# Moving a generated convolution filter forward and into fewer accumulation banks, in a two-block transformer kernel

## The chip, the cores and the metric

The kernel runs on one core of one Trainium2 chip. A core has TensorE (matrix products), VectorE and ScalarE (elementwise work), GpSimd, and SyncE, which issues the transfers here. Each engine works through its own queue in order, and semaphores tie the queues together. Matrix products go to eight accumulation banks of 512 float32 columns, and VectorE or ScalarE take the results out of them. The metric is the device time of one launch in microseconds, the median over runs.

## The reference

Two blocks, each of depth 2, on one sequence of 512 tokens of width 1024. The first block is not touched here. The second has a context of 256 tokens beside the sequence, and does the same layer once for the context and twice for the sequence:

```
px = (rmsnorm(x, g) * (1 + sc1) + sh1) @ w_in
q = rope2d(rmsnorm(px[q], g_q)); k = rope2d(rmsnorm(px[k], g_k)); v = px[v]
attn = blocked_attention(q, concat(kc, k), concat(vc, v))
four = real(fft2(px[f])) @ w_fourier
h = sin(fr1 * (z @ w1 + b1)); h = sin(fr2 * (h @ w2 + b2)); h = h @ w3
two = concat(h_fwd * decay, 0, reversed(h_bwd * decay))
filt = two / sum(abs(two))
hy = x0 * (irfft(rfft(x1 * v) * rfft(filt)) + bias)
x = x + ga1 * rmsnorm(concat(attn, four, hy) @ w_out, g_post)
x = x + ga2 * rmsnorm(conv_ffn(x, w_up, w_c, w_down), g_post_ffn)
```

The filter `filt` depends on no token: it is made from the layer's parameters alone. Fourier transforms are products with cosine and sine tables.

## The kernel before

`run2(is_ctx, l)` holds one layer of the second block, once per engine. It runs first for the context (`n` = 256 columns, `B` = 2 blocks of 128), then twice for the sequence (`n` = 512, `B` = 4); below these are the context pass and the wide layers. Each opens with the input projection: 14 products, "slots" 0 to 13, of a 1024x128 weight with the activations. Every product is done in three parts of 8 matmuls (high weight by high activation, high by low, low by high), so 24 matmuls for a slot. The first two slots are done together (`product_pair`), the rest one by one (`product3`), into banks 0 and 1 in turn. For each slot ScalarE rounds the weight to its high part (`w_high`, L1472), and VectorE and GpSimd subtract that from the weight, half each, for the low part (`w_low`, L1947 and L2274). The high and low parts have two buffers each, so `w_high(j + 2)` waits until slot j is done. Weights come from a ring of four slots that SyncE fills.

Other work is written between the slots by hand, in a table `between` for each engine: the steps listed under j come after slot j on TensorE, and after `w_high(j + 2)` or `w_low(j + 2)` on ScalarE and VectorE. These steps are:

- the filter: `filter_layer(0)` (TensorE), `filter_arg(0)` (VectorE, eight dependent instructions, L1964 to L1971), `filter_sin(0)` (ScalarE), the same three for layer 1, `filter_out` (TensorE, one product of 512 columns for each block), `filter_decay` (VectorE: one multiplication for each block, L1976, and two sums of 256 columns for each, L1979 and L1980), `filter_abs` (VectorE, one reduction over all blocks, L1985), `filter_norm` (TensorE, two products of one column, L944), `filter_inv` (VectorE), and `spectrum(f)` with `spec_copy(f)`;
- the heads: `head_square`, `head_sum`, `head_rstd`, `head_norm` and `head_turn` of the key and four query groups, in order;
- `values2`, which transposes the values, and `fourier_in`, which does the transform along channels.

The filter's sine needs another ScalarE table than the logarithm and exponential that the heads need; after `filter_sin(1)` the table of those is loaded by hand (L1509).

After slot 13 come the transform along tokens (slots 14 and 15, L1002 and L1003), taken out of banks 0 and 1 by `take(14)` (ScalarE) and `take(15)` (VectorE), and then attention in pairs of heads: `scores(p)` (L1026), the row maximum (VectorE, L2050), the exponential (ScalarE, L1533), the scaling by the row sum, `probs_t` (L1045) and `values_p` (L1056). `scores(p)` waits for the exponentials of pair p - 1. The product with the Fourier weight, `fourier_out` (slots 16 and 17, L1066), stands between `scores(0)` and `scores(1)`.

The filter's output uses banks 4 to 7, `values2` bank 4, `filter_norm` bank 5, the spectra banks 6 and 7, `fourier_in` banks 4 to 7.

Of the kernel before, what the change touches and what calls it, by code (L numbers as in the profile page):

```python
# [100 lines left out]
def counts2(blocks, queries_ctx):  # L101
# [6 lines left out]
        hn_squared=5, hn_summed=5, hn_normed=5, turn_ready=5, hn_turned=5, v2_ready=1, v2_copied=1,  # L108
# [66 lines left out]
def build(nc, x_in, ctx_in, pos, w1, mla_w, p1, consts, consts2, cond, wmod, modp, w2, p2, tables, tabs_c, rope2, out):  # L175
    with ExitStack() as ctx:
# [116 lines left out]
        def view2(is_ctx):  # L293

            n = LC if is_ctx else T
            def cut(t, count, base=0):
# [9 lines left out]
                ZT=big[0:33, 26 * n:27 * n], HABS=big[:, 26 * n:26 * n + 256], H12=big[0:64, 27 * n:28 * n],  # L306
# [10 lines left out]
                VNEW=VCS[:, 0:LC] if is_ctx else VALL[:, LC:LC + T], W=LC if is_ctx else LC + T,  # L317
# [203 lines left out]
        def _(pe):  # L521
# [332 lines left out]
            def run2(is_ctx, l):  # L854
# [50 lines left out]
                def head_turn(i):  # L905

                    pe.wait_ge(*at2("hn_normed", i + 1))
                    if i:
                        pe.wait_ge(*at2("hn_turned", i))
# [49 lines left out]
                def values2():  # L959

                    pe.wait_ge(*at2("flt_decayed", B))
                    pe.wait_ge(*at2("acc2_0_free", 1))
                    pe.sem_inc(waits_passed, 1)
                    for b in range(B):
                        mm = pe.transpose(ps[4][:, b * P:(b + 1) * P], PX2[0][:, b * P:(b + 1) * P], ident)
                    mm.then_inc(sm2["v2_ready"], 1)

                def fourier_in():
# [3 lines left out]
                    pe.wait_ge(*at2("v2_copied", 1))  # L972
                    pe.wait_ge(*at2("flt_inv", 1))
                    pe.wait_ge(*at2("spec_copied", B))
                    for b in range(B):
                        bank = ps[4 + b]
                        for i in range(2):
# [1492 lines left out]
```

## Time and profile before

| | |
|---|---|
| median of 3 runs | 2467.8 us (2467.61 to 2470.11) |
| the profiled execution | 2470.11 us, span 2468.3 us |
| mean granted TensorE clock | 0.988 of full speed |
| TensorE busy | 2334.3 us, 95% of the span |
| VectorE, ScalarE, GpSimd busy | 1619.0, 1016.0, 705.9 us |
| projection stage, context pass | 748.9 to 803.9 us |
| projection stage, first wide layer | 1123.3 to 1222.0 us |
| projection stage, second wide layer | from 1805.7 us |

Times inside the profile count from the start of its span. The profiled execution's own time is 1.8 us above its span, and 2.3 us above the median. A row of a timeline gives start, duration, engine, line and operation, and in square brackets how long the engine had been idle and what released it. Several like instructions may be merged to one row.

### The profile page before, as it was taken

To read this page: it belongs to the slowest core of one execution; us is meant where nothing else is said; L and a number is where in the kernel's file an instruction comes from. 1 tells how busy PE (TensorE), PEld (TensorE's weight loads), DVE (VectorE), ACT (ScalarE), POOL (GpSimd) and SP (SyncE) were. 2 spreads that over 40 slices of the span, in tenths; PEclk is the share of its full clock that TensorE was granted. 3 is DMA by queue.
4 is the path that set the end of the run, shared out by engine and by line. 5 is a ranking of instruction groups with operands and counts; after the bars stand their busy time and mean duration, and the time that the engine had idled before them with its cause. 6 is when DMAs were issued, how large, how long until landed. Compare 5 with 4: busy or idle time off the path is not lost.

```text
span 2468.3 us, 35168 instructions
## 1 busy us (share of the span) xinstructions
PE 2334.3 (95%) x12018; PEld 1821.8 (74%) x12018; DVE 1619.0 (66%) x2702; ACT 1016.0 (41%) x1662; POOL 705.9 (29%) x438
## 2 busy tenths in 40 slices
PE   8999889999878899989999999999999999999998
PEld 5767566776568689967766788888677667888886
DVE  7776578765587577546484576776565854776665
ACT  4344523345534466544262444442242524444421
POOL 3211033211143356632101333334221013333342
PEclk9999999999999999999999999999999999999999
DMA  5421224412144145543110234446422102344464
GB/s 209 168 73 62 76 103 153 166 45 69 60 158 128 64 143 184 174 151 112 69 52 1 94 136 153 144 143 238 170 104 77 52 1 94 136 143 138 145 232 143
DMA packets 81104, 293.98 MB, mean 119 GB/s; under 512 B 9009, under 2 KB 10450, under 8 KB 79028
## 3 DMA queue, kind: packets, MB, share of 16 engines
q1 hardware_dynamic: 80948, 292.03, 34.6%
q8 instruction: 82, 1.34, 0.2%
q14 instruction: 74, 0.61, 0.1%
HBM read 289.90 MB, written 2.10 MB: 118 GB/s over the span
## 4 chain that ended last, share of the span: by engine, by line
PE 52%; DVE 2%; issue 1%; ACT 1%; DVEq 0%; ACTq 0%
PE banks L1147 6%; PE banks L1149 6%; PE banks L1143 6%; PE banks L1172 3%; PE banks L1166 3%; PE banks L1165 3%; PE banks L874 3%; PE banks L875 3%; PE banks L879 3%; PE banks L1026 2%; PE banks L1045 2%; PE banks L1056 2%; PE banks L896 1%; PE banks L891 1%; PE banks L892 1%
## 5 line engine op out<-in xcount | busy, mean ns | idle before, releaser
L1472 ACT ACTIVATE wh_t<-ring 128x1024 fp32r<-128x1024 f32 x264 | 279.0, 1058 | 496.6 <-PE banks L1149 297.9
L1947 DVE TENSOR_TENSOR wl_t<-ring,wh_t 128x512 fp32r<-128x512 f32 x264 | 202.7, 769 | 286.5 <-ACT wh_t L1472 281.8
L2274 POOL TENSOR_TENSOR wl_t<-ring,wh_t 128x512 fp32r<-128x512 f32 x132 | 223.5, 1696 | 513.3 <-ACT wh_t L1472 491.9
L2312 POOL TENSOR_TENSOR wl_t<-ring,wh_t 128x512 fp32r<-128x512 f32 x132 | 236.5, 1792 | 419.9 <-ACT wh_t L1472 419.8
L2241 POOL TENSOR_TENSOR wl_t<-ring,wh_t 128x512 fp32r<-128x512 f32 x72 | 122.8, 1708 | 470.0 <-ACT wh_t L1230 454.1
L1149 PE MATMUL banks<-xl_t,wh_t 128*128 128x512 f32 (+1 forms) x960 | 203.0, 354 | 0.0
L1147 PE MATMUL banks<-xh_t,wl_t 128*128 128x512 f32 (+1 forms) x960 | 203.0, 354 | 0.0
L1143 PE MATMUL banks<-xh_t,wh_t 128*128 128x512 f32 (+1 forms) x960 | 203.0, 354 | 0.0
L1165 PE MATMUL banks<-gh_t,wh_t 128*128 128x512 f32 (+1 forms) x528 | 180.6, 354 | 1.0 <-ACT wh_t L1472 1.0
L1166 PE MATMUL banks<-gl_t,wh_t 128*128 128x512 f32 (+1 forms) x528 | 180.3, 354 | 0.0
L1149 PEld LDWEIGHTS banks<-xl_t,wh_t 128*128 128x128 f32 x960 | 161.4, 189 | 25.0
L1143 PEld LDWEIGHTS banks<-xh_t,wh_t 128*128 128x128 f32 x960 | 161.4, 189 | 24.9
L1147 PEld LDWEIGHTS banks<-xh_t,wl_t 128*128 128x128 f32 x960 | 161.4, 189 | 24.9
L874 PE MATMUL banks<-xh_t,wh_t 128*128 128x512 f32 (+1 forms) x480 | 173.6, 374 | 0.8 <-ACT wh_t L1472 0.8
L875 PE MATMUL banks<-xl_t,wh_t 128*128 128x512 f32 (+1 forms) x480 | 164.0, 354 | 0.0
L1670 DVE CUSTOM_DVE_ANT_0 banks<-m_t 128x1024 f32<-128x1024 f32 x96 | 158.0, 1646 | 1.7
L2169 DVE CUSTOM_DVE_ANT_0 m_t<-m_t 128x1024 f32<-128x1024 f32 x96 | 151.7, 1580 | 8.3 <-DMA m_t<-wmod_d 7.1
L553 PE MATMUL banks<-xh_t,wh_t 128*128 128x512 f32 x320 | 127.9, 400 | 5.9 <-DVE y_t L1885 5.0
L554 PE MATMUL banks<-xl_t,wh_t 128*128 128x512 f32 x320 | 124.7, 390 | 0.0
L1172 PE MATMUL banks<-gh_t,wl_t 128*128 128x512 f32 (+1 forms) x528 | 114.7, 354 | 0.2 <-POOL wl_t L2274 0.2
L1165 PEld LDWEIGHTS banks<-gh_t,wh_t 128*128 128x128 f32 x528 | 99.8, 189 | 15.2 <-ACT wh_t L1472 1.2
L1166 PEld LDWEIGHTS banks<-gl_t,wh_t 128*128 128x128 f32 x528 | 99.8, 189 | 13.7
(376 smaller groups left out, 4658.2 us busy)
## 6 DMA issues: line engine op xcount, KB each, us to landing
ring<-w_d SPq DMA_DIRECT2D x338, 512.0 KB, 4.0
m_t<-wmod_d SPq DMA_DIRECT2D x160, 512.0 KB, 3.5
qh_t<-tables_d SPq DMA_DIRECT2D x6, 1024.0 KB, 4.7
m_t<-tables_d SPq DMA_DIRECT2D x6, 1024.0 KB, 7.0
par<-p_d SPq DMA_DIRECT2D x4, 696.0 KB, 5.5
x_t<-x_in_d SPq DMA_DIRECT2D x4, 512.0 KB, 7.1
big<-tables_d SPq DMA_DIRECT2D x2, 1024.0 KB
out_d<-x_t SPq DMA_DIRECT2D x4, 512.0 KB, 2.8
```

Source lines behind the costliest of these rows:

```text
L874: pe.matmul(dst, hi[:, k * P:(k + 1) * P], xh[k], start=k == 0, stop=False)
L875: pe.matmul(dst, hi[:, k * P:(k + 1) * P], xl[k], start=False, stop=False)
L1143: pe.matmul(dst, hi[:, k * P:(k + 1) * P], xh[k], start=k == 0, stop=False)
L1147: pe.matmul(dst, lo[:, k * P:(k + 1) * P], xh[k], start=False, stop=False)
L1149: mm = pe.matmul(dst, hi[:, k * P:(k + 1) * P], xl[k], start=False, stop=k == KD - 1)
L1165: pe.matmul(dst, hi[:, o:o + P], v["GH"][k + u], start=k + u == 0, stop=False)
L1166: pe.matmul(dst, hi[:, o:o + P], v["GL"][k + u], start=False, stop=False)
L1172: mm = pe.matmul(dst, lo[:, o:o + P], v["GH"][k + u], start=False, stop=k + u == FK - 1)
L1472: nc.scalar.activation(WH[j % 2], slot2(j), ACT.Copy).then_inc(sm2["w2_hi"], 1)
L1947: nc.vector.tensor_tensor(WL[j % 2][:, 512:1024], slot2(j)[:, 512:1024], WH[j % 2][:, 512:1024].bitcast(F32), ALU.subtract).then_inc(sm2[" ...
L2274: pool.tensor_tensor(WL[j % 2][:, 0:512], slot2(j)[:, 0:512], WH[j % 2][:, 0:512].bitcast(F32), ALU.subtract).then_inc(sm2["w2_lo_a"], 1)
L2312: pool.tensor_tensor(WL[q % 2][:, 0:512], slot2(24 + q)[:, 0:512], WH[q % 2][:, 0:512].bitcast(F32), ALU.subtract).then_inc(sm2["w2_lo_a"], 1)
```

## The change

Five edits, all in `run2`.

1. The filter steps move forward between the slots, and the head turns with them. `filter_layer(1)` goes from after slot 3 to after slot 2 on TensorE, `filter_out` from 5 to 3, `filter_norm` from 9 to 4, the spectra from 7 to 10 to 5 to 8. On VectorE `filter_arg(0)` goes from 1 to 0 and `filter_arg(1)` from 3 to 1, `filter_decay` from 5 to 2, `four_copy` from 11 to 10. On ScalarE `filter_sin(0)` goes from 1 to 0, `filter_sin(1)` with the table load from 3 to 1.
2. The filter's output uses banks 4 and 5 in turn, so that the product of block b waits for the multiplication of block b - 2. `values2` is cut into blocks over banks 4 and 5 in the same way, and `fourier_in` uses banks 6 and 7 in turn.
3. The absolute values are taken by one ScalarE instruction over the whole filter (new `filter_abs`, in place), where VectorE had one reduction. The sum over the blocks moves to `filter_norm`, which now does 8 products of one column for each of its two columns in a wide layer (4 in the context pass), where it did one.
4. `filter_norm` writes bank 3, and `head_turn(0)` waits for `filter_inv`.
5. `fourier_out` and its two takes move ahead of `scores(0)`.

```diff
 def filter_out():                                   # TensorE
     pe.wait_ge(*at2("flt_sin", 2))
     for b in range(B):
-        pe.matmul(ps[4 + b][:], v["H12"][:, b * P:(b + 1) * P], par2[0:64, P_W3:P_W3 + 512],
+        if b >= 2:
+            pe.wait_ge(*at2("flt_decayed", b - 1))
+        pe.matmul(ps[4 + b % 2][:], v["H12"][:, b * P:(b + 1) * P], par2[0:64, P_W3:P_W3 + 512],
                   start=True, stop=True).then_inc(sm2["flt_h"], 1)
 def filter_norm():                                  # TensorE
     pe.wait_ge(*at2("flt_abs", 1))
     for i in range(2):
-        mm = pe.matmul(ps[5][:, i:i + 1], v["HABS"][:, i * P:(i + 1) * P], ones[:, 0:1], start=True, stop=True)
+        for b in range(B):
+            for d in range(2):
+                mm = pe.matmul(ps[3][:, i:i + 1], v["HF"][b][:, d * 256 + i * P:d * 256 + (i + 1) * P], ones[:, 0:1],
+                               start=b + d == 0, stop=b == B - 1 and d == 1)
     mm.then_inc(sm2["flt_norm"], 1)
 def values2():                                      # TensorE
-    pe.wait_ge(*at2("flt_decayed", B))
-    pe.wait_ge(*at2("acc2_0_free", 1))
-    pe.sem_inc(waits_passed, 1)
     for b in range(B):
-        mm = pe.transpose(ps[4][:, b * P:(b + 1) * P], PX2[0][:, b * P:(b + 1) * P], ident)
-    mm.then_inc(sm2["v2_ready"], 1)
+        pe.wait_ge(*at2("v2_copied", b - 1)) if b >= 2 else pe.wait_ge(*at2("flt_decayed", B))
+        pe.wait_ge(*at2("acc2_0_free", 1))
+        pe.sem_inc(waits_passed, 1)
+        pe.transpose(ps[4 + b % 2][:, 0:P], PX2[0][:, b * P:(b + 1) * P], ident).then_inc(sm2["v2_ready"], 1)
-between = {1: [lambda: filter_layer(0)], 3: [lambda: filter_layer(1), lambda: head_sum(0)],
-           5: [filter_out, lambda: head_sum(1)], 6: [values2, lambda: head_sum(2)],
-           7: [lambda: spectrum(0), lambda: head_sum(3)],
-           8: [lambda: spectrum(1), lambda: head_turn(0), lambda: head_sum(4)],
-           9: ([lambda: spectrum(2)] if B > 2 else []) + [filter_norm, lambda: head_turn(1)],
-           10: ([lambda: spectrum(3)] if B > 2 else []) + [lambda: head_turn(2)],
-           11: [fourier_in, lambda: head_turn(3)], 12: [lambda: head_turn(4)]}
+between = {1: [lambda: filter_layer(0)], 2: [lambda: filter_layer(1)], 3: [filter_out, lambda: head_sum(0)],
+           4: [filter_norm], 5: [lambda: spectrum(0), lambda: head_turn(0), lambda: head_sum(1)],
+           6: [lambda: spectrum(1), values2, lambda: head_sum(2)],
+           7: ([lambda: spectrum(2)] if B > 2 else []) + [lambda: head_turn(1), lambda: head_sum(3)],
+           8: ([lambda: spectrum(3)] if B > 2 else []) + [lambda: head_turn(2), lambda: head_sum(4)],
+           9: [lambda: head_turn(3)], 10: [lambda: head_turn(4)], 11: [fourier_in]}
...
+pe.wait_ge(*at2("acc2_0_free", 8))                  # fourier_out, now ahead of the loop over pairs
+pe.wait_ge(*at2("acc2_1_free", 8))
...
 for p in range(pairs + 2):
     if p < pairs:
         scores(p)
-    if p == 0:
-        fourier_out()
+def filter_abs():                                   # ScalarE
+    act.wait_ge(*at2("flt_sums", 1))
+    nc.scalar.activation(big[:, 14 * n:14 * n + 512 * B], big[:, 14 * n:14 * n + 512 * B], ACT.Abs).then_inc(sm2["flt_abs"], 1)
-between = {1: [lambda: filter_sin(0)], 2: [lambda: head_square(0)],
-           3: [lambda: filter_sin(1), lambda: nc.scalar.preload_act_table_set(LNEXP), lambda: head_square(1)],
-           4: [lambda: head_square(2), lambda: head_rstd(0)], 5: [lambda: head_square(3), lambda: head_rstd(1)],
-           6: [lambda: head_square(4), lambda: head_rstd(2)],
-           7: [lambda: spec_copy(0), lambda: head_rstd(3)], 8: [lambda: spec_copy(1), lambda: head_rstd(4)],
-           9: [lambda: spec_copy(2)] if B > 2 else [], 10: [lambda: spec_copy(3)] if B > 2 else []}
+between = {0: [lambda: filter_sin(0)], 1: [lambda: filter_sin(1), lambda: nc.scalar.preload_act_table_set(LNEXP), lambda: head_square(0)],
+           2: [lambda: head_square(1), filter_abs, lambda: head_rstd(0)], 3: [lambda: head_square(2)],
+           4: [lambda: spec_copy(0), lambda: head_square(3), lambda: head_rstd(1)],
+           5: [lambda: spec_copy(1), lambda: head_square(4), lambda: head_rstd(2)],
+           6: ([lambda: spec_copy(2)] if B > 2 else []) + [lambda: head_rstd(3)],
+           7: ([lambda: spec_copy(3)] if B > 2 else []) + [lambda: head_rstd(4)]}
-between = {1: [lambda: filter_arg(0)], 3: [lambda: filter_arg(1)], 4: [lambda: head_norm(0)],      # VectorE
-           5: [filter_decay, lambda: head_norm(1)], 6: [values2, lambda: head_norm(2)],
-           7: [filter_abs, lambda: head_norm(3)], 8: [lambda: head_turn(0), lambda: head_norm(4)],
-           9: [filter_inv, lambda: head_turn(1)], 10: [lambda: head_turn(2)], 11: [four_copy, lambda: head_turn(3)],
-           12: [lambda: head_turn(4)]}
+between = {0: [lambda: filter_arg(0)], 1: [lambda: filter_arg(1)], 2: [filter_decay, lambda: head_norm(0)],
+           3: [filter_inv], 4: [lambda: head_turn(0), lambda: head_norm(1)],
+           5: [values2, lambda: head_norm(2)], 6: [lambda: head_turn(1), lambda: head_norm(3)],
+           7: [lambda: head_turn(2), lambda: head_norm(4)],
+           8: [lambda: head_turn(3)], 9: [lambda: head_turn(4)], 10: [four_copy]}
```

## Rows read from the trace of the kernel before

**Rows 1.** The page: its span and TensorE's busy time.
```profile
span 2468.3 us, 35168 instructions
...
PE 2334.3 (95%) x12018; PEld 1821.8 (74%) x12018; DVE 1619.0 (66%) x2702; ACT 1016.0 (41%) x1662; POOL 705.9 (29%) x438
```
**Rows 2.** Windows over the projection stages: length, busy time of each engine, clock.
```profile
core 0: us, PE busy (x) PEld busy (x) DVE busy (x) ACT busy (x) POOL busy (x), PEclk, DMA share, GB/s
1123.30:1222.00 98.70, 98.70 (x410) 75.76 (x410) 56.07 (x83) 32.56 (x43) 20.45 (x13) 1.00 0.25 86
...
748.90:803.90 55.00, 48.97 (x347) 44.84 (x347) 43.20 (x75) 26.05 (x42) 19.68 (x13) 1.00 0.41 125
```
**Rows 3.** Chain that ended last, first wide layer: start, duration, engine, line.
```profile
1128.19 1.81 PE banks L879 x8
...
1133.63 1.81 PE banks L879 x8
...
1148.40 3.63 PE banks L937 x8
...
1189.24 0.34 PE banks L944 x4
```
**Rows 4.** Timeline of ScalarE and VectorE, first wide layer, slots 1 to 3.
```profile
1125.41 0.80 DVE L1964 TENSOR_SCALAR big<-banks,par 64x512 f32<-64x512 f32 x1
...
1130.47 0.63 ACT L1497 ACTIVATE big<-big 64x512 f32<-64x512 f32 x1 [4.75 <-DVE big L1971]
...
1142.88 1.28 ACT L1509 ACT_TABLE_LOAD   x1
1144.18 0.63 ACT L1486 ACTIVATE prob_t<-big 128x512 f32<-128x512 f32 x1
1144.72 0.58 ACT L1446 ACTIVATE big<-banks 128x512 f32<-128x512 f32 x1
1145.19 1.05 ACT L1472 ACTIVATE wh_t<-ring 128x1024 fp32r<-128x1024 f32 x1
```
**Rows 5.** Timeline of VectorE, first wide layer: `filter_decay`.
```profile
1150.14 2.62 DVE L1976 TENSOR_TENSOR big<-banks,big 128x512 f32<-128x512 f32 x4
...
1155.15 0.42 DVE L1980 TENSOR_TENSOR big<-big 128x256 f32<-128x256 f32 x1
```
**Rows 6.** Timeline of all engines, first wide layer, start of attention.
```profile
1235.75 0.69 DVE L1956 COPY big<-banks 128x512 f32<-128x512 f32 x1 [8.91 <-PE banks L1003]
...
1237.13 3.70 PE L1066 MATMUL banks<-big,par 128*128 128x512 f32 x8
...
1239.90 0.20 ACT L1533 ACTIVATION_READ_ACCUMULATOR prob_t<-banks,st_t 128x1 f32 x1
...
1240.76 1.56 PE L1026 MATMUL banks<-kh_t,big 64*128 64x512 f32 x8
...
1245.28 1.56 PE L1026 MATMUL banks<-kh_t,big 64*128 64x512 f32 x8 [1.49 <-ACT prob_t L1533]
```
**Rows 7.** Timeline of the context pass, projection stage and start of attention.
```profile
751.71 0.53 DVE L1964 TENSOR_SCALAR big<-banks,par 64x256 f32<-64x256 f32 x1
...
755.43 0.42 ACT L1497 ACTIVATE big<-big 64x256 f32<-64x256 f32 x1 [3.83 <-DVE big L1971]
...
756.00 0.61 PE L932 MATMUL banks<-big,par 64*64 64x256 f32 x2 [0.51 <-ACT big L1497]
...
800.53 0.67 PE L911 MATMUL banks<-big,cst 128*128 128x256 f32 x2 [0.91 <-DVE big L2007]
...
810.51 0.70 PE L1026 MATMUL banks<-vd_t,big 64*128 64x256 f32 x4
```
**Rows 8.** Timeline of TensorE, first block: two waits and their lengths.
```profile
263.29 0.49 PE L732 MATMUL banks<-big 64*128 64x128 f32 x4 [2.58 <-DVE sp_even L1846]
...
329.99 0.50 PE L553 MATMUL banks<-xh_t,wh_t 128*128 128x512 f32 x1 [2.04 <-DVE y_t L1885]
```
**Rows 9.** Windows behind those two waits.
```profile
264.00:268.00 4.00, 4.00 (x14) 3.21 (x14) 4.00 (x7) 3.07 (x7) 1.51 (x1) 0.57 0.39 131
...
330.00:334.00 4.00, 4.00 (x18) 3.31 (x19) 3.96 (x4) 0.51 (x1) 3.84 (x3) 1.00 0.44 142
```

More of the change, by code:

```diff
@@ L107, in counts2 @@
         xs2=16, xl2=16, acc2=80, acc2_0_free=40, acc2_1_free=40, down_used=20,
-        hn_squared=5, hn_summed=5, hn_normed=5, turn_ready=5, hn_turned=5, v2_ready=1, v2_copied=1,
+        hn_squared=5, hn_summed=5, hn_normed=5, turn_ready=5, hn_turned=5, v2_ready=blocks, v2_copied=blocks,
         flt_in=2, flt_arg=2, flt_sin=2, flt_h=blocks, flt_decayed=blocks, flt_sums=1, flt_abs=1, flt_norm=1,
@@ L907, in head_turn @@
                     pe.wait_ge(*at2("hn_normed", i + 1))
-                    if i:
+                    if i == 0:
+                        pe.wait_ge(*at2("flt_inv", 1))
+                    else:
                         pe.wait_ge(*at2("hn_turned", i))
@@ L971, in fourier_in @@
                     pe.wait_ge(*at2("acc2_1_free", 4))
-                    pe.wait_ge(*at2("v2_copied", 1))
-                    pe.wait_ge(*at2("flt_inv", 1))
-                    pe.wait_ge(*at2("spec_copied", B))
                     for b in range(B):
-                        bank = ps[4 + b]
+                        bank = ps[6 + b % 2]
+                        pe.wait_ge(*at2("four_copied", b - 1)) if b >= 2 else pe.wait_ge(*at2("spec_copied", B))
                         for i in range(2):
@@ L1004, in run2 @@
                     mm.then_inc(sm2["acc2"], 1)
+                pe.wait_ge(*at2("acc2_0_free", 8))
+                pe.wait_ge(*at2("acc2_1_free", 8))
+                for i in range(2):
+                    dst = acc(16 + i)
+                    for k in range(2):
+                        mm = pe.matmul(dst, par2[:, NP2 + k * 256 + i * P:NP2 + k * 256 + (i + 1) * P], PX2[6 + k], start=k == 0, stop=k == 1)
+                    mm.then_inc(sm2["acc2"], 1)
                 KB = v["W"] // P
@@ L1057, in values_p @@
                     mm.then_inc(sm2["o2"], 1)
-                def fourier_out():
-                    pe.wait_ge(*at2("acc2_0_free", 8))
-                    pe.wait_ge(*at2("acc2_1_free", 8))
-                    for i in range(2):
-                        dst = acc(16 + i)
-                        for k in range(2):
-                            mm = pe.matmul(dst, par2[:, NP2 + k * 256 + i * P:NP2 + k * 256 + (i + 1) * P], PX2[6 + k], start=k == 0, stop=k == 1)
-                        mm.then_inc(sm2["acc2"], 1)
                 for p in range(pairs + 2):
@@ L1524, in run2 @@
                 take(14, v["PX"][6])
+                take(16, v["Y"][4])
                 for p in range(len(tiles) // 2 + 1):
@@ L1534, in run2 @@
                                                  bias=st_t[:, 32 + i:33 + i], accum_out=st_t[:, 64 + i:65 + i]).then_inc(sm2["pe2"], 1)
-                    if p == 0:
-                        take(16, v["Y"][4])
                     if p >= 1:
@@ L1981, in filter_decay @@
                     ins.then_inc(sm2["flt_sums"], 1)
[L1983 to L1986 removed]
                 def filter_inv():
                     dve.wait_ge(*at2("flt_norm", 1))
[L1991 removed]
+                    link(nc.vector.tensor_scalar(ninv[:], ps[3][:, 0:2], float(n), None, ALU.mult))
                     nc.vector.reciprocal(ninv[:], ninv[:]).then_inc(sm2["flt_inv"], 1)
@@ L2009, in values2 @@
                 def values2():
-                    dve.wait_ge(*at2("v2_ready", 1))
-                    nc.vector.tensor_copy(v["VNEW"], ps[4][:, 0:n]).then_inc(sm2["v2_copied"], 1)
+                    for b in range(B):
+                        dve.wait_ge(*at2("v2_ready", b + 1))
+                        nc.vector.tensor_copy(v["V"][v["V0"] + b], ps[4 + b % 2][:, 0:P]).then_inc(sm2["v2_copied"], 1)
                 def four_copy():
@@ L2042, in run2 @@
                 take(15, v["PX"][7])
+                take(17, v["Y"][5])
                 pairs = len(tiles) // 2
@@ L2082, in run2 @@
                         probs(2 * p + 1)
-                    if p == 0:
-                        take(17, v["Y"][5])
                     if 0 <= p - 2 < pairs:
```

14 lines of the change are left out of this document (5 added, 9 removed).

## The prediction

> **What bounds the kernel now.** I read the page first: TensorE is busy for 2334.3 of 2468.3 us, so the question in every stage is whether TensorE waits there [rows 1]. The windows over the stages that the change touches say it plainly. In the projection of the first wide layer TensorE is busy for all 98.70 us; in the same stage of the context pass for 48.97 of 55.00, so it waits 6.03 us there, at six places, the first 0.51 us and the last 0.91 us [rows 2, 7]. The chain that ended last runs through TensorE in the wide stage, with no other engine in it; slots lie end to end at 1133.63 - 1128.19 = 5.44 us [rows 3]. So the wide stages have no wait that could be removed. All that moving work can do there is to leave the stage full or to put holes in it, and every matmul added lengthens it. Last I read the timelines of ScalarE and VectorE around the filter, since their queues are what the change reorders [rows 4 to 6].
>
> **The filter chain against the slots (edit 1), one wide layer.** I count from the end of the first two slots, 1123.3 us in the trace, and walk the three queues in their new order with the old durations. A 512-column VectorE instruction takes 0.69 us, about 0.6 back to back [rows 6].
>
> `filter_layer(0)` ends at 1.0. `filter_arg(0)` takes 5.0 us (first instruction at 1125.41, the sine that follows at 1130.47), the sine 0.63 [rows 4]: 1.1 + 5.0 + 0.7 = 6.8. TensorE ends slot 2 at 1.0 + 5.44 = 6.4 and now wants the sine for `filter_layer(1)`, which once stood a slot later. It starts at 6.9: **wait 0.45**.
>
> It ends at 7.9, slot 3 runs to 13.3. `w_high(3)` is now behind the first sine, and comes at 6.7 to 7.7, in time. VectorE does `take(1)` and `w_low(3)` until 8.5 and `filter_arg(1)` until 13.5; the sine ends at 14.2. `filter_out` starts at 14.3: **wait 1.0**.
>
> Behind the sine on ScalarE stand the table load 1.28, `head_square(0)` 0.6, `take(2)` 0.5, and only then `w_high(4)` 1.0 [rows 4]: it ends at 17.6. VectorE has `w_low(4)` ahead of `filter_decay`, so it ends that at 18.3 and the first multiplication, 2.62 / 4 = 0.65 us [rows 5], at 18.95. Before, nobody waited for this, since each block had a bank. Now the product of block 2 needs block 0's bank (edit 2). A block's product is 3.63 / 4 = 0.91 us [rows 3], so two are done at 16.15, and the third starts at 19.05: **wait 2.9**. Fewer banks turn the late `w_high(4)` into a hole.
>
> From there on the queues just fit. `filter_out` ends at 20.9, `head_sum(0)` at 21.7, slot 4 at 27.1. VectorE ends its multiplications at 21.6 and the eight sums, 1155.15 + 0.42 - 1150.14 - 2.62 = 2.8 us [rows 5], at 24.4. `filter_abs` on ScalarE is not in the trace. By two rows, 1.05 us for 1024 columns and 0.63 for 512, it costs 0.82 ns for each further column, so 1.05 + 0.84 = 1.9 us for 2048 [rows 4]: until 26.3, 0.8 us ahead of `filter_norm`. Behind it wait `head_rstd(0)` (1.4 us) and `w_high(5)`, until 28.75; slot 5 wants it at 29.8. Cover is 1.0 us; anything beyond that comes out as a wait. What VectorE saves by not doing the reduction is worth nothing, as TensorE never waited for it. Later slots have several us of room.
>
> **`filter_norm` (edit 3).** It had 2 products, 4 matmul instructions, 0.34 us [rows 3], so 0.085 us for an instruction. Now 16 products, 32 instructions: 2.7 us, **+2.35** in a wide layer, +1.0 in the context pass. All of it is on TensorE. Against the old row nothing less is likely, since each still loads its own 128x128 weights; three times as much would need each to be alone.
> The Trainium skill (TensorE: Matmul & The Clock Gate, LDWEIGHTS) gives a weight load as its columns over 1.2 per ns, 107 ns for 128 columns. By it 32 would take 3.4 us, 0.7 us more for a wide layer; the row has less, and the measurement decides.
>
> **`values2` in blocks.** The last two transposes each wait for a copy: an estimated 0.2 us twice, **+0.4**; between 0 and 1.3 (two whole 512-column copies). `fourier_in` over two banks: 0.9 us for each block's products against a 0.65 us copy, covered, 0. Transfers: the cosine and sine tables of the next step are issued some slots earlier; nobody waits for them now, so 0.
>
> **`fourier_out` ahead of `scores(0)` (edit 5), one wide layer.** Now TensorE ends slot 15 at 1235.7, runs `scores(0)` (1.49 us) and then `fourier_out` until 1240.76, when `scores(1)` starts [rows 6]. The exponentials that `scores(1)` needs end at 1239.90 + 0.20 = 1240.10, 3.0 us behind `scores(0)`: `fourier_out` hides them. After the change TensorE must first wait for `take(15)` (0.69 us from 1235.75, so 0.8), runs `fourier_out` 3.63 and `scores(0)` 1.49, and has nothing to do for 3.0 us. `scores(1)` starts 8.9 us after slot 15, not 5.05: **+3.85**. It isn't caught up: TensorE already idles 1.49 us before `scores(2)` [rows 6], and that hole stays.
>
> **The clock.** After a wait of 2.58 us the granted clock was 0.57 over the next 4 us, thus mostly the lower of its two levels, 1.2 instead of 2.4 GHz; after a wait of 2.04 us it stayed at 1.00 [rows 8, 9]. The holes of 2.9 and 3.0 us are both longer. The first costs 4 x 0.43 = **1.7** us, as slot 4 is all TensorE. Of the second only `scores(1)` is certainly on the path; it doubles: **1.5**. Bounds: 0 and 1.7 each.
>
> **Context pass.** `filter_arg(0)` and signals take 755.43 - 751.71 = 3.7 us [rows 7], against a slot of about 2.9 (an estimate: half of 5.44 and a little). The same walk gives waits of 1.8 for `filter_layer(1)`, 1.9 for `filter_out`, 1.6 for `filter_norm` (the absolute values are late here), and 2.3 in four small ones: 7.6 in place of the 6.0 it has. With `filter_norm` +1.0: **+2.7**; bounds -5.0 (every wait gone) and +8.7 (all new ones on top). The start of attention, with half the columns: **+2.2**, between 0 and the 3.85 of a wide layer. Together +4.9.
>
> **Sum.** A wide layer: 0.45 + 1.0 + 2.9 + 1.7 + 2.35 + 0.4 + 3.85 + 1.5 = 14.15; two of them 28.3; with the context pass 33.2. The profiled execution took 2470.1 us, so 2503.3; it lies 2.3 above the median of the runs, which puts the median at 2501.0 us.
>
> **Rivals.**
> - The clock stays up: the holes lie behind busy stretches. For it: the wait of 2.04 us left it at 1.00; against: 2.58 us did not. 6.4 us less: 2494.6.
> - ScalarE's absolute value makes it late: it changes the table set. Then two loads of 1.28 us [rows 4] stand before `w_high(5)`, 2.56 against 1.0 of cover and 0.4 more for `filter_norm`: about 1.4 in each wide layer and 2.6 in the context pass, 5.4 together: 2506.4. No row shows this function. The Trainium skill (ScalarE: Activation LUTs, Table sets: the hidden batching unit) says that cheap functions such as copy, identity and absolute value come with every set, so no load; by it this rival falls.
> - The front fits: `w_high(4)` isn't late, because the queues move on faster than I walk them. Then only `filter_norm`, `values2`, attention and its clock remain, 8.1 in each wide layer and 3.2 in the context pass, 19.4: 2487. Against it: the chain of 5.0 and 0.7 us is longer than a slot of 5.44 already.
> - Not slower: the context pass loses its 6.0 us of waits, since the head turns at which it waited come earlier, and this pays for `filter_norm` in all three passes, 5.7. That decides only if the wide stages stay full and attention has its hole covered by something: 2467.5. The reordered queues speak for the first half; nothing in the rows for the rest, since two orderings alone, `take(15)` and the exponentials, already cost 3.85 twice.
>
> **Chances.** The forecast 0.60, the clock stays up 0.15, late absolute value 0.10, the front fits 0.10, not slower 0.05. The time is that of the first, 2501. To leave out no more than 2 in 10 the range goes from 2485 (front fits, and a little less) to 2512 (late absolute value and 5 us more of waits in the context pass). A measurement of this kernel tells about 0.2% (5 us) from no change. Slower by more 0.95, within it 0.03, faster 0.02.
>
> **What would show it.** In a wide layer after the change: a wait of about 3 us inside `filter_out`, before its third block, released by VectorE's multiplication; waits near 0.5 and 1 us before `filter_layer(1)` and `filter_out`; 32 one-column matmuls in about 2.7 us; a wait of about 3 us before `scores(1)` released by the exponential, and 0.8 before `fourier_out`; the clock at 0.5 behind the two long ones. The projection stage of a wide layer grows from 98.7 to about 107.5 us. Wrong it would be if VectorE got to `filter_decay` before the second block was done, or if pairs of heads behind `scores(1)` ran faster than now.

## The result, and the profile after

| | before | after |
|---|---|---|
| median of the runs | 2467.98 us (4 runs, 2467.61 to 2470.11) | 2509.4 us (4 runs, 2506.66 to 2512.61) |
| profiled execution | 2470.1 us, span 2468.3 | 2509.16 us, span 2507.4 |
| ratio | | 1.0167, 95% interval 1.0149 to 1.0184 |

The change made the kernel 41 us slower by the medians, 39.1 us by the two profiled spans; the forecast was 33. The page of after, against [rows 1]:

```profile
span 2507.4 us, 35322 instructions
...
PE 2359.0 (94%) x12086; PEld 1837.5 (73%) x12086; DVE 1613.6 (64%) x2706; ACT 1019.9 (41%) x1665; POOL 704.7 (28%) x438
```

TensorE has 68 more matmul records and is busy 24.7 us longer, and it idles 14 us more. To see where, I cut both traces at the same instructions of TensorE: the filter's first product (L930, in before L928), the first product of slot 14 (L1002 in both), and `scores(1)` (L1035, in before L1026).

| piece | before | after | difference | forecast |
|---|---|---|---|---|
| ahead of it | 748.88 | 748.89 | 0 | 0 |
| context pass, projection | 55.03 | 58.24 | +3.21 | +2.7 |
| context pass, slot 14 to `scores(1)` | 6.60 | 8.87 | +2.27 | +2.2 |
| from there to the first wide layer | 312.74 | 317.40 | +4.66 | 0 |
| wide layer 0, projection | 98.57 | 109.51 | +10.94 | +8.8 |
| wide layer 0, slot 14 to `scores(1)` | 18.94 | 22.84 | +3.90 | +5.35 |
| between the wide layers | 564.94 | 564.50 | -0.44 | 0 |
| wide layer 1, both pieces | 117.55 | 132.11 | +14.56 | +14.15 |
| behind it | 545.05 | 545.04 | 0 | 0 |

Windows over the projection of the first wide layer and of the context pass in after, which answer to [rows 2] (columns as there):

```profile
1133.40:1242.91 109.51, 105.98 (x437) 79.87 (x437) 55.67 (x85) 33.86 (x44) 19.00 (x13) 0.97 0.23 77
```
```profile
748.89:807.13 58.24, 53.72 (x359) 49.00 (x359) 37.79 (x75) 26.91 (x43) 20.78 (x13) 0.94 0.38 118
```

The wide stage was full and now has 3.53 us of idle time and a clock under 1.00. The context stage waits less than before, 4.52 us instead of 6.03, and is longer all the same; its clock is 0.94. TensorE's timeline in the front of the wide stage of after:

```profile
1147.27 1.98 PE L941 MATMUL banks<-par,big 64*128 64x512 f32 x4 [0.44 <-ACT big L1494]
1151.97 3.78 PE L941 MATMUL banks<-par,big 64*128 64x512 f32 x4 [2.72 <-DVE big L1976]
1155.68 2.07 PE L903 MATMUL banks<-prob_t,cst 128*128 128x512 f32 x2
...
1161.74 1.98 PE L879 MATMUL banks<-xh_t,wl_t 128*128 128x512 f32 x8
1163.55 3.63 PE L950 MATMUL banks<-cst,big 128*128 128x1 f32 x32
```

The second row is the hole, between block 1 and block 2 of `filter_out`; its four instructions then take 3.78 us where the first four took 1.98. The windows behind it (length, TensorE busy, granted clock, DMA) say why:

```profile
1149.20:1152.00 2.80, 0.08 (x2) 0.98 0.00 0
1152.00:1154.00 2.00, 2.00 (x3) 0.50 0.24 18
1154.00:1156.00 2.00, 2.00 (x4) 0.50 0.67 244
1156.00:1158.00 2.00, 2.00 (x4) 0.50 0.00 0
1158.00:1159.00 1.00, 1.00 (x4) 0.64 0.00 0
1159.00:1162.00 3.00, 3.00 (x15) 1.00 0.00 0
```

The granted clock is given as a share of 2.4 GHz: three whole windows are at 0.50, the lower level of 1.2 GHz. The third product waits for VectorE's first multiplication with the decay, which stands behind `w_low(4)` and so behind `w_high(4)`. ScalarE's timeline shows what makes `w_high(4)` late, and further down the absolute values:

```profile
1146.59 0.63 ACT L1494 ACTIVATE big<-big 64x512 f32<-64x512 f32 x1 [5.70 <-DVE big L1971]
1147.23 1.28 ACT L1509 ACT_TABLE_LOAD   x1
1148.53 0.63 ACT L1483 ACTIVATE prob_t<-big 128x512 f32<-128x512 f32 x1
1149.06 0.58 ACT L1443 ACTIVATE big<-banks 128x512 f32<-128x512 f32 x1
1149.54 1.05 ACT L1469 ACTIVATE wh_t<-ring 128x1024 fp32r<-128x1024 f32 x1
...
1159.31 1.92 ACT L1498 ACTIVATE big<-big 128x2048 f32<-128x2048 f32 x1 [8.21 <-DVE big L1980]
```

The four pieces of work between the sine and the end of `w_high(4)` are those of [rows 4], and no table load stands before the absolute values. At the start of attention, against [rows 6]:

```profile
1257.64 3.67 PE L1012 MATMUL banks<-big,par 128*128 128x512 f32 x8 [0.83 <-issue]
1261.24 1.56 PE L1035 MATMUL banks<-kh_t,big 64*128 64x512 f32 x8
1265.75 1.56 PE L1035 MATMUL banks<-kh_t,big 64*128 64x512 f32 x8 [2.95 <-ACT prob_t L1535]
```
```profile
1265.80:1269.80 4.00, 2.97 (x20) 1.00 0.05 18
```

`fourier_out` waits 0.83 us for its input, then `scores(1)` waits 2.95 us for the exponentials, and behind that the clock is at 1.00.

### The profile page after: what moved, and what is told of

Read it like the earlier page. It is cut to its first block, busy times and chain, and to the rows that moved or that the text cites. A ratio compares the mean times of both kernels' runs of the same rounds, so it can differ in the third digit from the quotient of the medians.

```text
span 2507.4 us, 35322 instructions
## 1 busy us (share of the span) xinstructions
PE 2359.0 (94%) x12086; PEld 1837.5 (73%) x12086; DVE 1613.6 (64%) x2706; ACT 1019.9 (41%) x1665; POOL 704.7 (28%) x438
## 4 chain that ended last, share of the span: by engine, by line
PE 51%; DVE 2%; issue 1%; ACT 1%; DVEq 0%; ACTq 0%
PE banks L1140 6%; PE banks L1144 6%; PE banks L1146 6%; PE banks L1163 3%; PE banks L1162 3%; PE banks L1169 3%; PE banks L874 3%; PE banks L875 3%; PE banks L879 3%; PE banks L1035 2%; PE banks L1065 2%; PE banks L1054 2%; PE banks L891 1%; PE banks L896 1%; PE banks L892 1%
## 5 line engine op out<-in xcount | busy, mean ns | idle before, releaser
L1140 PEld LDWEIGHTS banks<-xh_t,wh_t 128*128 128x128 f32 x960 | 161.4, 189 | 24.9
L874 PEld LDWEIGHTS banks<-xh_t,wh_t 128*128 128x128 f32 x480 | 92.6, 193 | 23.9 <-issue 7.5
```

Source lines behind the costliest of these rows:

```text
L874: pe.matmul(dst, hi[:, k * P:(k + 1) * P], xh[k], start=k == 0, stop=False)
L1140: pe.matmul(dst, hi[:, k * P:(k + 1) * P], xh[k], start=k == 0, stop=False)
```

## Experiments

Every kernel was timed in five rounds beside the kernel before, whose median was 2469.3 us there. In their traces the part ahead of the context pass, the same code in all but experiment 12, differs by some 2 us from one execution to the next; so each is judged by its pieces, cut as above. "After" with its pieces is the table above.

### 1. Four banks for the filter's products

```
-                        if b >= 2:
-                            pe.wait_ge(*at2("flt_decayed", b - 1))
-                        pe.matmul(ps[4 + b % 2][:], v["H12"][:, b * P:(b + 1) * P], ...
+                        pe.matmul(ps[4 + b][:], v["H12"][:, b * P:(b + 1) * P], ...
```


> The changed kernel, with four banks for the filter's output again (banks 4 to 7) and no wait between its blocks; all else as changed. Theory (the hole in filter_out is the shared bank meeting a late w_high(4), and the clock falls because of the hole): the wait of 2.7 us and the 3.3 us that the lower clock costs behind it go away in each wide layer, but slot 4 then ends about 6 us earlier than the absolute values are ready, and filter_norm gets a wait of about 1.3 us. Net 4.7 us for each wide layer, 9.4 together: 2500 us against 2509.4. Rival (the hole is the late filter chain as such, whatever the banks): the wait only moves, less than 3 us gained, 2507 or more.

Measured: 1.0153 (1.0139 to 1.0167). Wide projections 107.80 and 107.84 us, only 1.7 and 1.4 less. `filter_out` is whole again, but what follows stands earlier against VectorE and ScalarE. TensorE's row of `filter_norm`, and two windows:

```profile
1154.31 4.46 PE L948 MATMUL banks<-cst,big 128*128 128x1 f32 x32 [1.03 <-ACT big L1496]
```
```profile
1156.00:1158.00 2.00, 2.00 (x17) 0.78 0.00 0
1158.00:1160.00 2.00, 2.00 (x7) 0.50 0.11 23
```
A wait of 1.03 us for the absolute values takes the place of 2.72 us, and the clock falls again, now behind that wait and inside a row of products without a gap. So the shared bank made the hole, as the theory said, but its gain of 4.7 us a layer did not come: most of the price is charged elsewhere when the hole goes. In time the run is at the border of the rival, 2506.6 us.

### 2. `fourier_out` back behind the first scores

```
+                    if p == 0:
+                        fourier_out()
```
(the same lines ahead of `scores(0)` are gone, and its two copies are back in their places)

> The changed kernel, with the product with the Fourier weight and its two takes behind scores(0) again. Theory (it covered the row maximum and the exponentials of the first pair): scores(1) starts 3.9 us earlier in each wide layer and 2.3 us earlier in the context pass, 10.1 together, and the lower clock that followed in the context pass's attention, 1.7 us, may go with it: 2497.5 to 2499.3 us. Rival (attention catches a late start up, or only the 0.8 us for take(15) is lost): 2 to 3 us, 2507.

Measured: 1.0099 (1.0084 to 1.0115). The three starts of attention are back at 6.60 and 18.95 us, and from the context pass to the first wide layer it took 312.75 us as before. By the spans 16.4 us: 10.1 at the three starts, 4.65 in the 300 us behind the context pass, and 1.9 ahead of it, where the two are the same. More than either number expected, by the 4.65.

### 3. Idle products in the hole

```
+                        if b == 2:
+                            for _ in range(5):
+                                pe.matmul(ps[3][:, 0:256], ident, cst[:, 0:256], start=True, stop=True)
```
An idle product is one whose result nobody reads.

> The changed kernel, with five idle products of 256 columns (about 2.3 us of TensorE work whose result nobody reads) put into the hole of 2.7 us in filter_out of the wide layers. Theory (what follows the hole is slow because the clock fell in it): the granted clock stays at 1.00, the work behind the hole takes 8.3 us instead of 11.6, 3.3 us gained in each wide layer: 2502.8 us, though TensorE has more to do. Rival (those matmuls are slow for another reason, such as waiting for low weights): no gain, 2509.

Measured: 1.0149 (1.0135 to 1.0163). TensorE in the first wide layer, with a window behind:

```profile
1149.11 2.42 PE L941 MATMUL banks<-cst 128*128 128x256 f32 x10
1151.90 1.98 PE L944 MATMUL banks<-par,big 64*128 64x512 f32 x4 [0.36 <-DVE big L1979]
1153.81 1.12 PE L903 MATMUL banks<-prob_t,cst 128*128 128x512 f32 x2
...
1160.24 3.62 PE L953 MATMUL banks<-cst,big 128*128 128x1 f32 x32
```
```profile
1152.00:1156.00 4.00, 4.00 (x12) 1.00 0.39 131
```
The third filter product starts no earlier, but the clock stays at 1.00: from it to `filter_norm` 1160.24 - 1151.90 = 8.34 us, in after 1163.55 - 1151.97 = 11.58. The clock behind the hole costs **3.24 us**. The stage falls by exactly that, 109.51 to 106.27. In the second wide layer it falls only by 1.4, its clock still 0.98: there the clock fell again, behind the row of `filter_norm`, though TensorE had not waited in the 8 us ahead of that row. In the first layer the same row left it at 1.00.

### 4. The row of one-column products twice

```
+                    for _ in range(2):
                         for i in range(2):
                             for b in range(B):
```


> The changed kernel, with the one-column products of filter_norm done twice (the second time over the first, same result). This is the price of one such matmul instruction in a long row of them, 80 more in all. At the 0.109 us that they take in the changed kernel: 8.7 us more, 2518 us. At the 0.085 us that the prediction took from the row of four: 6.8 us, 2516.2. If part of their 3.5 us were a wait for the absolute values and not work: under 4 us.

Measured: 1.022 (1.0206 to 1.0234); wide projections 116.34 and 116.07, +6.8 for 32 instructions where 3.5 was the price. The row, and windows in it:

```profile
1165.83 8.73 PE L951 MATMUL banks<-cst,big 128*128 128x1 f32 x64
```
```profile
1168.00:1170.00 2.00, 2.00 (x21) 1.00 0.54 125
1170.00:1172.00 2.00, 2.00 (x17) 0.81 0.36 145
1172.00:1174.00 2.00, 2.00 (x12) 0.50 0.00 0
```
TensorE is busy all the time, and the clock falls. Both prices of an instruction in the expectation were too low for the time, 2525 us: the fall of the clock comes on top. That named a second cause, which experiments 9 to 11 take up.

### 5. The reduction on VectorE as before, two products left

```
-        nc.scalar.activation(big[:, 14 * n:14 * n + 512 * B], ..., ACT.Abs).then_inc(sm2["flt_abs"], 1)
+        nc.vector.tensor_reduce(v["HABS"], ..., AX_X, ALU.add, apply_absolute_value=True)...
```


> The kernel after, with the sum of the filter's absolute values made as before: one reduction on VectorE (3.77 us in a wide layer), and two one-column products instead of 32 (16 in the context pass) in the new place. Reference is the kernel after, at 1.0167 of the kernel before, 2509 us. Theory (the 32 one-column products cost their 3.49 us of TensorE, 0.109 us each, whatever stands around them): the row of 32 leaves 0.35 us in its place, so each wide projection stage falls from 109.4 us by 3.15 us to about 106.2, the context stage by 1.5 us, the whole by 7.8 us: about 2501.5 us, 1.0135. Rival (VectorE's 3.77 us of reduction lies between the last product with the decay and the normalization of head 0, and TensorE has less work with which to wait for it): the products with ones wait 1 us or more, head_turn(0) waits too, and the clock falls behind that: a stage of 108 us or more, 2505 us or above.

Measured: 1.0148 (1.0132 to 1.0163). Wide projections 106.47 and 106.87: -3.0 and -2.4, near the theory's -3.15. The context stage gained nothing, 58.79 us: there the products wait 3.1 us for the reduction where they waited 1.3 for the absolute values. So the wide stages went by the theory and the context stage by the rival, and the whole, 2505.1 us, lies where the rival put it.

### 6. The table load behind `w_high(4)`

```
-  1: [lambda: filter_sin(1), lambda: nc.scalar.preload_act_table_set(LNEXP), lambda: head_square(0)],
-  2: [lambda: head_square(1), ...
+  1: [lambda: filter_sin(1)],
+  2: [lambda: nc.scalar.preload_act_table_set(LNEXP), lambda: head_square(0), lambda: head_square(1), ...
```


> The kernel after, with ScalarE's table load (1.28 us) and the first head's squares (0.63 us) moved behind the copy w_high(4) on ScalarE. Nothing is left out. Reference is the kernel after, 2509 us, 1.0167. The hole of 2.72 us ahead of the third filter product ends with VectorE's first product with the decay, which stands behind w_low(4) and so behind w_high(4). Theory (the hole is made by ScalarE's queue, and the clock falls because of the hole): w_high(4) comes 1.9 us earlier, the hole shrinks to about 0.8 us, the clock stays at 1.00 behind it, and each wide projection stage falls by 1.9 + 3.3 = 5.2 us from 109.4 to 104.2; the whole by some 10 to 11 us: 2498.5 us, 1.0123. Rival (the clock falls all the same a few us later, in the row of one-column products, as it did with four banks): only the 1.9 us, perhaps less, per stage: 107.5 us or more, 2505 us, 1.0150.

Measured: 1.015 (1.0136 to 1.0164). The hole shrank as expected:

```profile
1142.02 2.94 PE L941 MATMUL banks<-par,big 64*128 64x512 f32 x4 [0.77 <-DVE big L1976]
...
1153.63 4.13 PE L950 MATMUL banks<-cst,big 128*128 128x1 f32 x32
```
```profile
1144.00:1146.00 2.00, 2.00 (x5) 0.50 0.64 238
1146.00:1148.00 2.00, 2.00 (x5) 0.50 0.00 0
1158.00:1160.00 2.00, 2.00 (x6) 0.50 0.05 6
```
But the clock fell behind 0.77 us of waiting too, came back, and fell again in the row of one-column products: the stage took 110.77 us (109.19 in the other layer), no better than after. Only the context stage gained, 55.54. Theory half right (queue makes the hole), half wrong (the length of the hole does not decide the clock). It is in keeping with the Trainium skill (TensorE: Matmul & The Clock Gate, A second HAM failure mode: psum-queue depth-cycling), which tells of another kernel, in bf16, whose frequent brief stops between groups of products, at banks used in turn, made the clock swing.

### 7. The new order alone

Experiments 1, 2 and 5 together: what is left is the order of the steps.

> The kernel after with three of its edits undone: four banks for the filter's products (no wait on the decay), the reduction on VectorE with two products, and fourier_out behind the first scores. What is left is the new order of the side steps over the slots of the projection. Theory (the new order costs what its own waits take, and these are small): wide projection stages of 98.6 + 0.44 (wait of the filter's product for the second sine) + 0.7 (waits of values2), 99.8 us each; the context stage +1.5; the start of attention as before, 18.95; in all 2468 + 2.4 + 1.5 = 2472 us, 1.0016. Rival (the order itself is what starves TensorE: fewer heads' sums and turns are left to stand in between, the clock falls in the front): wide stages of 103 us or more, 2478 us or more, 1.004 or more.

Measured: 1.0098 (1.0083 to 1.0113), wide projections 107.69 and 106.36. The theory fell, and the rival's time held, though not by starving TensorE of heads' work: it is one wait. TensorE's one long wait, with the window on it and two behind:

```profile
1157.30 0.79 PE L946 MATMUL banks<-cst,big 128*128 128x1 f32 x4 [3.67 <-DVE big L1982]
```
```profile
1156.00:1158.00 2.00, 0.70 (x4) 0.90 0.00 0
1158.00:1160.00 2.00, 1.53 (x4) 0.50 0.00 0
1160.00:1162.00 2.00, 2.00 (x6) 0.50 0.57 217
```
In the new order `filter_norm` comes so early that the old reduction on VectorE is 3.67 us late for it. The move of the sum to TensorE doesn't pay in this order either: experiment 1, which differs in the projection stage by nothing else, has 1.03 us of that wait instead of 3.67, but 3.15 us more of products, and its stages of 107.80 and 107.84 us are no shorter.

### 8. `fourier_out` ahead of the scores, in the kernel before

```
+                pe.wait_ge(*at2("acc2_1_free", 8))
+                for i in range(2):
+                    dst = acc(16 + i)
...
-                    if p == 0:
-                        fourier_out()
```


> The kernel BEFORE with one part of the change alone: fourier_out ahead of the first scores, with the two copies out of its banks on ScalarE and VectorE placed accordingly. Theory (the part's price is its own, independent of the front): the start of attention 18.95 to 22.84 us in each wide layer, 6.60 to 8.87 in the context pass, and behind the latter the clock stands at its lower level for a while, 4.65 us up to the first wide layer: 2468.3 + 7.8 + 2.3 + 4.7 = 2483 us, 1.0060. Rival (the 4.65 us between the context pass and the first wide layer come from the context front, which is later by 3.2 us, and not from this part): 2478.4 us, 1.0041.

Measured: 1.0051 (1.0038 to 1.0065). The three starts are 8.87, 22.84 and 22.84 us, those of after to 0.01: this part's own price is 10.1 us, whatever the front does. From the context pass to the first wide layer it took 314.57 us, 1.8 more than before: neither the 4.65 of the theory nor the 0 of the rival.

### 9. The doubled row with 64 columns instead of one

```
-   mm = pe.matmul(ps[3][:, i:i + 1], v["HF"][b][...], ones[:, 0:1], ...
+   mm = pe.matmul(ps[3][:, 64 * i:64 * i + 64], v["HF"][b][...], ones[:, 0:64], ...
```


> As the kernel with its row of products with ones made twice (64 in a wide layer), but with 64 columns of ones streamed through each product instead of one, in both rounds; the reader takes the same two columns. That kernel stands at 1.022 of the kernel before, its wide projection stages at 116.3 and 116.1 us, and the granted clock fell to 0.50 in the middle of the row with TensorE busy all the time. Theory (a product's time here is the load of its weights, so it stays near 0.109 us; the clock fell because little streams through the array behind each load): the row lasts 7.0 us at clock 1.00, nothing falls in it, the stage is 109.5 + 3.5 = 113 us, the whole 2516 to 2517 us, 1.0195. Rival 1 (the row's length is what counts, not its columns): clock at 0.50 in the row again, 116 us, 1.022. Rival 2 (64 columns cost more than the load, twice 0.109 us): the stage is 120 us or more, 1.025 or more.

Measured: 1.0204 (1.019 to 1.0218); wide projections 112.75 and 112.82 us, the 113 of the theory. Against experiment 4, the row and a window:

```profile
1165.69 7.25 PE L951 MATMUL banks<-cst,big 128*128 128x64 f32 x64
```
```profile
1170.00:1174.00 4.00, 4.00 (x33) 1.00 0.22 89
```
64 times the columns in the same 0.11 us an instruction, and no fall in the row, in either wide layer; in experiment 4 it fell in the row of both. The fall ahead of it, behind the hole of `filter_out`, is in both kernels.

### 10. The sum of absolute values on TensorE, in the kernel before

```
-  7: [lambda: spec_copy(0), lambda: head_rstd(3)],               (ScalarE)
+  7: [lambda: spec_copy(0), lambda: head_rstd(3), filter_abs],
-  7: [filter_abs, lambda: head_norm(3)],                          (VectorE)
+  7: [lambda: head_norm(3)],
-  mm = pe.matmul(ps[5][:, i:i + 1], v["HABS"][:, i * P:(i + 1) * P], ones[:, 0:1], start=True, stop=True)
+  for b in range(B):
+      for d in range(2):
+          mm = pe.matmul(ps[5][:, i:i + 1], v["HF"][b][:, d * 256 + i * P:d * 256 + (i + 1) * P], ones[:, 0:1], ...
```


> The kernel BEFORE with one part of the change alone: the absolute values on ScalarE behind the copy of the first spectrum, the reduction on VectorE gone, and 32 one-column products (16 in the context pass) in the old, late place of the normalization. Theory (the part costs TensorE's time for its products and no wait): wide projection stages 98.6 + 3.15 = 101.75 us, the context stage 55.0 + 1.5, 2468.3 + 7.8 = 2476 us, 1.0032. Rival (the row of 32 one-column products lets the clock fall wherever it stands, or ScalarE's 1.92 us of absolute values in the queue holds up w_high): 104 us or more a stage, 2481 us or more.

Measured: 1.0039 (1.0025 to 1.0052). Wide projections 103.29 and 103.35 us, with no idle time at all, so the absolute values on ScalarE hold nothing up: +4.7, of which 3.15 are the products, and the rest, 1.6, is clock. TensorE's row, and the window behind:

```profile
1188.96 3.63 PE L946 MATMUL banks<-cst,big 128*128 128x1 f32 x32
```
```profile
1193.00:1197.00 4.00, 4.00 (x11) 0.61 0.00 0
```
The context stage stayed at 55.01 us: its 16 instructions went into waits that were there (idle time 6.03 to 4.77).

### 11. Three losses treated at once

Experiment 6, two idle products in the rest of the hole, and `fourier_out` back.

> The kernel after with three of the losses treated at once: the table load behind w_high(4), two idle products of 256 columns in what is left of the hole (0.8 us) ahead of the third filter product, and fourier_out back behind the first scores. Nothing is left out. Theory (the granted clock falls because TensorE stands still for 0.8 us or more in the filter products, and stays up if it doesn't): wide projection stages of 98.6 + 0.44 + 0.92 + 3.15 + 0.37 = 103.5 us, the context stage 55.5, the start of attention as before: 2468.3 + 0.5 + 2 x 4.9 = 2478.6 us, 1.0044. Rival (it isn't the hole: the filter products, which fill half of the array's rows, and the one-column row let it fall, as with the table load moved alone): stages of 109 us or more, 2491 us or more, 1.0095.

Measured: 1.0072 (1.0058 to 1.0086), wide projections 107.77 and 106.17 us. The clock now holds at 1.00 through the filter products, and falls in the row of one-column products:

```profile
1138.48 1.98 PE L944 MATMUL banks<-par,big 64*128 64x512 f32 x4
...
1146.84 4.41 PE L953 MATMUL banks<-cst,big 128*128 128x1 f32 x32
```
```profile
1148.00:1150.00 2.00, 2.00 (x18) 0.87 0.00 0
1150.00:1152.00 2.00, 2.00 (x8) 0.50 0.30 49
```
Idle time in the stage is down to 0.81 us and the stage is still 9.2 us longer than before (7.6 in the second layer). The theory's 103.5 would have needed the clock. The same row with 64 columns instead of one was not tried here.

### 12. More idle products in two waits of the kernel before

```
-                fill(3 if is_ctx else 6)
+                fill(18 if is_ctx else 6)
...
+            fill(11)
             for j in range(2):
                 pe.wait_ge(*after_ctx("w2_hi", W2N + j + 1))
```
`fill(n)` issues n idle products.

> The kernel BEFORE with more idle products in two long waits of TensorE: 15 more (0.46 us each, 6.9 us of the 8.01 us idle) behind the sum ahead of the context pass's first product, and 11 (5.1 us of 6.06 us) ahead of the keys' and values' products behind the context pass. Theory (the waits end with ScalarE's and VectorE's work in any case, and the clock, at 0.50 for the first 4 to 6 us behind each of them, is kept up): 2.4 us and 1.2 us saved, 2464.7 us, 0.9985. Rival (the idle products are in the way: the awaited operand is there before they are through): same time or slower by up to 2 us.

Measured: 0.999 (0.9981 to 0.9999), the only kernel here under the one before, and by no more than its interval can just tell. Of the 3.6 us of span 2.7 were already gained ahead of the filled waits (L917 starts at 725.12 us, before at 727.85), where nothing was changed. From that row to the filter's first product it took 19.56 instead of 21.03 us: the first fill is worth about 1.5 us. The second is worth nothing: up to the first wide layer it took 312.74 us, as before.

## Why the prediction came out as it did

The direction, the place of the holes in the wide layers and what releases them came out as forecast; 8 us of the size did not. Of these, 4.66 lie between the context pass and the first wide layer; 1.7 in the stages that were forecast, -0.44 between the wide layers; and 2.3 come from taking off how far the profiled execution of before lay over its median, as that of after did not lie over its own. The 1.7 us are small by luck, since terms missed in opposite directions. A wide layer, term by term:

| term | forecast | after | |
|---|---|---|---|
| wait before `filter_layer(1)` | 0.45 | 0 | missed |
| wait for the second sine | 1.0 | 0.44 | half |
| hole in `filter_out` | 2.9 | 2.72 | right |
| clock behind it | 1.7 | 3.24 (experiment 3) | missed |
| `filter_norm` | 2.35 | 3.15 | missed |
| `values2` | 0.4 | 0.77: 0.37 wait, 0.4 longer instructions | half |
| `take(15)`, then `scores(1)` | 3.85 | 3.90 | right |
| clock behind it | 1.5 | 0 | missed |

The third column adds up to 14.2 of the 14.84 us of the first wide layer. The other 0.6 are in no wait, since the 3.53 us of idle time in the projection are 0.44, 2.72 and 0.37; what they are stays open.

**The queues.** The walk from the sine over the table load, `head_square(0)`, `take(2)`, `w_high(4)`, `w_low(4)` to the first decay was right to 0.2 us. The two waits ahead of it were overestimated by 1.0 us together: slot 2 took 5.68 us and not 5.44, so that the first sine was there in time, and the second ended 13.8 us into the stage where 14.2 was forecast. Experiment 6 moved the table load and so moved the hole, 2.72 to 0.77 us.

**`filter_norm`.** I priced an instruction at 0.085 us by four of them in [rows 3]. The row of 32 goes from 1163.55 to the next product 3.49 us later: 0.109 us each, so it adds 3.49 - 0.34 = 3.15 us. Four instructions were too few to give the spacing of a row. By the Trainium skill (TensorE: Matmul & The Clock Gate, LDWEIGHTS) a load of 128 columns takes 107 ns; the trace agrees with that and not with my reading. The row was also taken for TensorE's time only. Experiment 10 shows that the clock can fall behind it where TensorE has no gap in the whole stage, which makes it 4.7 us a layer. It doesn't fall there each time: in after, and in the first wide layer of experiment 3, the clock is at 1.00 behind the row, so in after this was not charged.

**The clock.** The step that failed was taking a clock's price from the length of the wait before it ([rows 8, 9]). Runs on both sides: behind 2.95 us before `scores(1)` it stayed at 1.00 (forecast 1.5 us lost in each wide layer), behind 0.77 us in experiment 6 it fell, and in experiments 4, 10 and 11 it fell with TensorE busy at the fall and for more than 8 us ahead of it. The price of one fall isn't fixed either: behind the hole of after it stayed at 0.50 for three windows of 2 us and cost 3.24 us, not the 1.7 that I took from one window of 4 us at 0.57; in experiment 10, 4 us at 0.61, it cost 1.6. In a wide layer the two errors all but cancel, 3.24 against 1.7 + 1.5 = 3.2. That is luck: the total is right to 0.7 us with the clock wrong in both places.

**The context pass.** +3.2 against +2.7 for its projection, by other steps. I forecast 7.6 us of waits in place of 6.0; after has 4.52. Those of `filter_layer(1)` and `filter_norm` came, 1.69 and 1.28 us for 1.8 and 1.6; the 1.9 before `filter_out` did not, TensorE doesn't wait there. The waits took 1.5 us off, 12 more instructions at 0.109 us put 1.3 on, and 3.4 are left, which the clock can explain: 0.94 over 58.24 us is 3.5 us lost. No run tests this by itself. I hadn't costed the clock there at all. The start of attention was right, 2.27 for 2.2.

**What was not foreseen: 4.66 us between the context pass and the first wide layer.** The code there is the same. After `scores(1)` of the context pass the clock falls, and it is low for longer than before 290 us later. Windows of after behind it and on the first wide layer's first sums, and one on the same sums in the kernel before:

```profile
818.00:822.00 4.00, 3.74 (x18) 0.50 0.00 0
...
1110.00:1114.00 4.00, 3.87 (x6) 0.62 0.81 275
```
```profile
1101.70:1105.70 4.00, 4.00 (x10) 1.00 0.81 288
```
The last two stand behind the same wait of 2.11 us. Of the 4.66 us, 1.68 are there by the first product of a rounded operand behind that attention, L891 (850.27 us in after, 843.10 in before), and 2.98 come at the second place. With `fourier_out` back (experiment 2) the 4.66 are gone; with it alone (experiment 8) they are 1.8; with four banks (experiment 1) 1.9. But experiment 7, with `fourier_out` back too, has 316.29 us, 3.6 more than before, and experiment 1 has no fall behind `scores(1)`, though `fourier_out` stands there as in after. So `fourier_out` in the context pass is not the only cause; that any shift of the work can bring some us there is likely, but not shown. Why the clock falls at either place in one kernel and not in another, these runs don't settle.

**The rivals.** Not the clock that stays up: in the first wide layer it cost 3.24 us. Not the late absolute values by a table load: in a wide layer of after they take 1.92 us and end 2.3 us ahead of `filter_norm`, with no load. They had that room only because the hole and the lower clock held TensorE up; without the hole `filter_norm` waits 1.03 us for them (experiment 1), and in the context pass 1.28 us. Not the front that fits: the hole of 2.72 us was there. Not the kernel no slower: even with three losses treated (experiment 11) or three edits undone (experiment 7) it stays 0.7 to 1% slower.

## What to carry to other kernels

Where TensorE is busy all of a stage, a reordering of the steps between can only take from it; look for what the new neighbours will wait for, and count the queue of every other engine up to the first operand. A sum over partitions by one-column products can be paid twice on TensorE, by 0.11 us an instruction and by the clock in or behind the row; in a row of 64, streaming 64 columns through the same weights cost nothing more and kept the clock up. And when a wait is removed, read the clock behind the place to which the work moves before booking the gain: closing the 2.72 us hole with four banks brought 1.7 us.

## What the runs showed of the hardware

- The granted clock fell to 0.50 in a row of 64 instructions of one column with TensorE busy for every us of it, and stayed at 1.00 in the same row with 64 columns (experiments 4 and 9, both wide layers). With a row of 32, no wait in the 8 us ahead of it and the same code, it fell in one wide layer of experiment 3 and not in the other. The length of a wait alone did not tell whether it fell: 0.77 us did, 2.95 us didn't.
- In a row of 32-bit products with weights of their own, an instruction took 0.109 us with one column (3.49 us for 32) and 0.110 us with 64 (experiment 9, next product 7.06 us behind the start of 64).
- ScalarE's absolute value needed no load of a table, with that of the logarithm and exponential in place, and took 1.92 us for 2048 columns, the 1.9 worked out from two shorter rows.
